# Order of the wide and narrow products within a tile of the feed-forward networks

## The chip, the cores and the metric

The kernel runs on one core of a Trainium2 chip. The metric is the device time of one execution in microseconds. Three runs of the kernel before gave 1494.68, 1495.36 and 1495.67 us, a median of 1495.36. The profile shown here is of another execution of the same kernel, which took 1495.12 us.

## The reference, cut to what matters

The program is two blocks in a row, on a sequence of 256 positions with 1024 features. Each block has two layers, and each layer is a token mixer followed by a feed-forward network. So there are four networks, numbered n = 0 to 3 in the kernel, and the change concerns these alone. All of them have this form:

```python
def conv_ffn(hn, w_in, conv_w, conv_b, w_out):
    a, u = jnp.split(hn @ w_in, 2, axis=-1)        # 1024 -> 2 x 2816
    a = depthwise_conv_of_width_3(a, conv_w) + conv_b
    return (act(a) * u) @ w_out                    # 2816 -> 1024
```

The arithmetic is float32, and the result has to agree with the reference to nearly that precision.

## The kernel before, in words

**Precision by splitting.** TensorE takes its operands in a 32-bit form of lower precision. The kernel therefore splits each float32 matrix into a high part and a low part, and adds three products: high weights by high activations, high weights by low activations, low weights by high activations. Weights are split on the way in: the DMA queue of SyncE brings a block of at most 2048 values per partition into one of four buffers `raw`, ScalarE rounds it into `w_hi` (three buffers, line 1055), VectorE subtracts to get `w_lo` (line 1440, in the place of `raw`). `PLAN` lists all 246 weight blocks in the order in which TensorE uses them.

**Two forms of the product.** In the mixers `gemm` (matmul at line 566) issues three products for each pair of a weight chunk and an activation chunk, each of 256 columns, or, where tokens are the output rows (the kinds v and uv), each of 512 columns. In the networks `gemm_halves` saves one: the high and the low activations of a chunk lie side by side in `x_two`, `xb_two` or `y_two`, 256 columns each. One product of 512 columns (line 591) multiplies the high weights by both, into the two halves of one PSUM bank. One product of 256 columns (line 595) multiplies the low weights by the high activations and adds to the first half. I call them **wide** and **narrow**. ScalarE and VectorE later add the two halves.

**Tiles.** A tile is one PSUM bank, that is 128 output features by 2 x 256 columns. An up block (`up_a` or `up_g`, 22 of them in a network) has two tiles with eight chunks each. The down projection has four groups of three blocks with 8, 8 and 6 chunks, and two tiles each, which accumulate over the three blocks. So a network has 44 up tiles and 16 + 8 down passes of 8 and 6 chunks, 352 + 176 = 528 wide and as many narrow products; the four networks have 2112 of each.

**Order.** Within a tile the chunks are taken two at a time: wide, wide, narrow, narrow, then the next two chunks. I call these four products a **round**. A tile of eight chunks has four rounds, one of six has three, and the four networks have 1056 rounds. The loop over `part` matters only in the first up block of a network, whose activations come in four pairs of chunks from the layer before: chunks 0 to 5 of both tiles come first, then 6 and 7 of both. There the wide product of a pair's first chunk waits for that pair (`todo`, filled by `BY_PAIR`, line 633). In the down blocks the first product of a block waits for the chunks of `y_two`.

TensorE signals `mm_done` once, at the end of a block. ScalarE and VectorE read PSUM after that, and the weight buffers are refilled after that. At the start of a block TensorE waits for its `w_lo` and for its banks to have been read.

TensorE loads a stationary operand of 128 x 128 for each product (the rows PEld of the profile); the load of the next product is issued while a product runs.

Of the kernel before, what the change touches and what calls it, by code (L numbers as in the profile page):

```python
# [14 lines left out]
P = 128  # L15
S = 256
# [25 lines left out]
BANK = 512  # L42
# [167 lines left out]
def two_blocks_kernel(nc, a):  # L210
    ctx = ExitStack()
    with ctx:
# [133 lines left out]
        def out_banks(b):  # L346
            at = (b.bank % 4) * BANK
            return (G if b.bank < 4 else A)[:, at:at + b.banks * BANK]
# [171 lines left out]
        def _(pe):  # L520
            me = Side(pe, None)
# [50 lines left out]
            def gemm_halves(i, both, chunks_at=()):  # L572

                b = PLAN[i]
                wh = w_hi[i % SPL][:, 0:b.used].rearrange("p (c n) -> p c n", c=b.kc)
                wl = w_lo[i % RAW][:, 0:b.used].rearrange("p (c n) -> p c n", c=b.kc)
                pe.wait_ge(w_lo_ready, i + 1)
                if b.freed:
                    pe.wait_ge(read_out, b.freed)
                todo = dict(chunks_at)  # L580
                dst, mm = out_banks(b), None
                parts = [range(b.kc)]
                if 6 in todo:
                    parts = [range(0, 6), range(6, 8)]
                for part in parts:
                    for off, _, pairs, c0, n, _ in b.tiles:
                        for k in part[::2]:
                            for wc, xc in pairs[k:k + 2]:
                                if xc in todo:
                                    me.take(*todo.pop(xc))  # L590
                                pe.matmul(dst[:, off:off + BANK], wh[:, wc, c0:c0 + P], both[:, xc, :, :],  # L591
                                          start=b.start and wc == 0, stop=b.stop and k + 2 == len(pairs),
                                          skip_group_check=True)
                            for wc, xc in pairs[k:k + 2]:
                                mm = pe.matmul(dst[:, off:off + S], wl[:, wc, c0:c0 + P], both[:, xc, 0, :], start=False,  # L595
                                               stop=b.stop and k + 2 == len(pairs), skip_group_check=True)
                me.give(mm, mm_done)

            def mean_square(chunks, outs):
# [35 lines left out]
            def ffn(n, between=()):  # L635
                i = first("up_a", n)
                both = x_two if n < 3 else xb_two
                for j in range(2 * PAIRS):
                    gemm_halves(i + j, both, BY_PAIR if j == 0 else ())
                    if j == 0:  # L640
                        norm()
                i += 2 * PAIRS
                for j in range(12):
                    wait = {0: {0: (y_ready, 4)}, 1: {8: (y_ready, 4)}, 2: {16: (y_ready, 3)}}.get(j, ())
                    gemm_halves(i + j, y_two, wait)
                    if j in between:
                        between[j]()
# [351 lines left out]
            for j in range(MH + 2):  # L999
# [15 lines left out]
                if j >= 2:  # L1015
# [6 lines left out]
                    if hd == 4:  # L1022
# [3 lines left out]
                              skip_group_check=True)  # L1026
                    mm = pe.matmul(A[:, o + P:o + S], v3[:, 1, hd * DH:(hd + 1) * DH], pm[:, S:S + P], start=False,
                                   stop=True, skip_group_check=True)
                    me.give(mm, pv_ready)
                if 1 <= j <= MH:  # L1030
                    me.take(prob_ready)
                    for k in range(3):
                        mm = pe.transpose(A[:, 2 * BANK + k * P:2 * BANK + (k + 1) * P], lm[:, (j - 1) % 2, k, :], ident)
# [1460 lines left out]
```

How the kernel before makes its waits and increments, by code:

```python
    def take(self, sem, events=1):  # L202
        self.taken[sem.name] = self.taken.get(sem.name, 0) + events
        self.eng.wait_ge(sem, self.taken[sem.name])
# [1 line left out]
    def settle(self):  # L206
        self.eng.wait_ge(*self.last)
# [221 lines left out]
        @block.sync  # L429
# [21 lines left out]
            def weights(i):  # L451
                b = PLAN[i]
                if i >= RAW:
                    sp.wait_ge(mm_done, i - RAW + 1)
                load(raw[i % RAW][:, 0:b.used],
                     a["weights"][OFFSETS[i] * P:OFFSETS[i + 1] * P].rearrange("(p n) -> p n", p=P), raw_in[i % RAW])
# [10 lines left out]
            def store_table(k):  # L467
                sp.wait_ge(tab_copied, k + 1)
                if k:
                    load(ctab_dram.rearrange("h p n -> p h n"), ctab[:, :, :], tab_out[k])
                else:
                    load(tab_dram.rearrange("h p n -> p h n"), tab.rearrange("p h r n -> p h (r n)"), tab_out[k])
# [1 line left out]
            def load_bias(c):  # L474
                if c == 0:
                    for s_ in tab_out:
                        sp.wait_ge(s_, 16)
                    sp.wait_ge(s5_kept, 1)
                rows, q, n = slice(NC * (c % 2), NC * (c % 2) + NC), c // 2, 2 * NC
                for k in range(CLASS):
# [15 lines left out]
                    load(s5_bc[:, :, :, :], a["s5_b"], s5b_in)  # L497
                if i == first("v", 1) + 1:
                    sp.wait_ge(v_made, 1)
                    load(v_dram, s5_made.rearrange("p r g c q n -> p (r g c q n)"), v_out)
# [475 lines left out]
            def head_read(hd):  # L976
                pe.wait_ge(pv_read, heads_before + hd + 1)
```

## Time and profile before

| | |
|---|---|
| median of three runs | 1495.36 us |
| the profiled execution | 1495.12 us |
| its span, first to last instruction | 1493.3 us |
| TensorE matmuls (PE) | 1475.4 us busy, 99% of the span |
| TensorE weight loads (PEld) | 1350.5 us, 90% |
| VectorE (DVE) | 1107.1 us, 74% |
| ScalarE (ACT) | 778.0 us, 52% |
| GpSimd (POOL) | 486.8 us, 33% |
| mean granted TensorE clock | 0.998 of full speed |

Matmuls are pipelined, so that the recorded durations of neighbours overlap. What a product costs is read from the distance between the starts of neighbours, not from its own duration. In the timeline each row gives the start, the length, the line and how many equal instructions in a row it stands for; the distance between two rows' starts, divided by the number of instructions between them, is the pace.

### The profile page before, as it was taken

The page shows a single profiled execution, that of the slowest core. Times are in us where ns is not written, and L with a number is a line of the kernel's source. Part 1 is how long each engine was busy: PE and PEld are TensorE (multiplying, and loading weights), DVE is VectorE, ACT ScalarE, POOL GpSimd, SP SyncE. Part 2 cuts the span into 40 slices and gives each one's busy share as a digit, 9 for nine tenths or more (in the row PEclk, how much of TensorE's full clock was granted, in tenths as well). Part 3 has the DMA queues.
Part 4 walks back from the last instruction along what each step waited for, and adds up shares of the span by engine and source line. Part 5 has one row for each costly group of instructions (what it writes and reads, how often), then busy time and mean ns, then how long its engine had stood idle before and what let it go on. Part 6 is the DMA issues. An engine that isn't in the chain of part 4 may idle for free.

```text
span 1493.3 us, 24840 instructions
## 1 busy us (share of the span) xinstructions
PE 1475.4 (99%) x10662; PEld 1350.5 (90%) x10662; DVE 1107.1 (74%) x1156; ACT 778.0 (52%) x888; POOL 486.8 (33%) x295
## 2 busy tenths in 40 slices
PE   9999999999999999999999999999999998999997
PEld 7999999888888999999888889989888898988886
DVE  7747666798787557666898667978987568689853
ACT  6433544665544334544766456356665445665632
POOL 3306200245698508000254744002454000135410
PEclk9999999999999999999999999999999999999999
DMA  7674344555566563366455444334545534355552
GB/s 280 227 213 182 128 180 173 191 180 193 183 212 239 174 250 142 142 236 251 171 196 195 159 163 163 143 113 169 197 178 181 196 128 144 141 174 194 190 183 78
DMA packets 48589, 270.01 MB, mean 181 GB/s; under 512 B 11488, under 2 KB 14816, under 8 KB 19552
## 3 DMA queue, kind: packets, MB, share of 16 engines
q1 hardware_dynamic: 48480, 268.43, 50.5%
q8 instruction: 84, 1.38, 0.4%
q14 instruction: 25, 0.20, 0.0%
HBM read 261.59 MB, written 6.82 MB: 180 GB/s over the span
## 4 chain that ended last, share of the span: by engine, by line
PE 95%; DVE 4%; ACT 1%; DMA 0%; issue 0%; SPq 0%; DVEq 0%; ACTq 0%
PE gemm L566 38%; PE gemm L591 22%; PE gemm L595 11%; PE aux L591 11%; PE aux L595 5%; DVE w_lo L1440 1%; PE aux L617 1%; PE aux L566 1%; PE gemm L676 1%; PE aux L793 0%; PE gemm L678 0%; PE aux L653 0%; PE aux L666 0%; PE gemm L993 0%; PE aux L658 0%; DMA raw<-in_weights 0%
## 5 line engine op out<-in xcount | busy, mean ns | idle before, releaser
L1440 DVE TENSOR_TENSOR w_lo<-raw,w_hi 128x2048 fp32r<-128x2048 f32 (+3 forms) x246 | 577.9, 2353 | 174.6 <-ACT w_hi L1055 173.1
L1055 ACT ACTIVATE w_hi<-raw 128x2048 fp32r<-128x2048 f32 (+3 forms) x246 | 457.0, 1858 | 309.2 <-PE gemm L566 180.7
L566 PE MATMUL gemm<-x_two,w_hi 128*128 128x256 f32 x1952 | 355.1, 284 | 0.0
L566 PEld LDWEIGHTS gemm<-x_two,w_hi 128*128 128x128 f32 x1952 | 303.5, 191 | 0.5
L566 PE MATMUL gemm<-x_two,w_lo 128*128 128x256 f32 x976 | 276.1, 283 | 0.0
L591 PE MATMUL gemm<-x_two,w_hi 128*128 128x512 f32 x672 | 211.6, 396 | 0.0
L2145 POOL TENSOR_TENSOR tmp<-tmp 128x512 f32<-128x512 f32 x24 | 39.8, 1658 | 475.6 <-ACT tmp L1082 462.5
L566 PEld LDWEIGHTS gemm<-x_two,w_lo 128*128 128x128 f32 x976 | 186.4, 191 | 0.0
L2267 POOL TENSOR_TENSOR cv<-cv,rstd 128x512 f32<-128x512 f32 x44 | 115.5, 2624 | 180.8 <-ACT cv L1135 180.8
L591 PE MATMUL gemm<-y_two,w_hi 128*128 128x512 f32 x528 | 166.3, 396 | 0.0
L595 PEld LDWEIGHTS gemm<-x_two,w_lo 128*128 128x128 f32 x672 | 126.2, 188 | 29.9
L2270 POOL TENSOR_TENSOR y_two<-cv,y_two 128x512 fp32r<-128x512 f32 x44 | 108.3, 2460 | 103.1 <-ACT y_two L1115 103.1
L595 PE MATMUL gemm<-x_two,w_lo 128*128 128x256 f32 x672 | 132.0, 278 | 0.0
L591 PE MATMUL aux<-x_two,w_hi 128*128 128x512 f32 x384 | 120.7, 396 | 0.0
L595 PEld LDWEIGHTS gemm<-y_two,w_lo 128*128 128x128 f32 x528 | 99.2, 188 | 23.5
L1535 DVE SCALAR_TENSOR_TENSOR cv<-ar,par,cv 128x255 f32<-128x255 f32 (+1 forms) x176 | 108.2, 655 | 6.2 <-ACT cv L1129 4.7
L595 PE MATMUL gemm<-y_two,w_lo 128*128 128x256 f32 x528 | 103.8, 278 | 0.0
L591 PEld LDWEIGHTS gemm<-x_two,w_hi 128*128 128x128 f32 x672 | 102.5, 189 | 0.2
L595 PEld LDWEIGHTS aux<-x_two,w_lo 128*128 128x128 f32 x384 | 72.1, 188 | 17.0
L591 PEld LDWEIGHTS gemm<-y_two,w_hi 128*128 128x128 f32 x528 | 80.4, 189 | 0.0
L1111 ACT ACTIVATE low<-gemm 128x512 f32<-128x512 f32 x56 | 33.4, 596 | 87.1 <-PE gemm L595 87.0
L595 PE MATMUL aux<-x_two,w_lo 128*128 128x256 f32 x384 | 75.5, 278 | 0.0
(382 smaller groups left out, 2659.5 us busy)
## 6 DMA issues: line engine op xcount, KB each, us to landing
raw<-in_weights SPq DMA_DIRECT2D x222, 1024.0 KB, 4.8
raw<-in_weights SPq DMA_DIRECT2D x16, 768.0 KB, 4.2
raw<-in_weights SPq DMA_DIRECT2D x8, 512.0 KB, 4.3
raw<-in_weights SPq DMA_DIRECT2D x4, 576.0 KB, 3.6
s_inputs<-s_made SPq DMA_DIRECT2D x1, 2048.0 KB, 8.8
s_outputs<-s_cw SPq DMA_DIRECT2D x1, 2048.0 KB, 11.9
s_v<-s_inputs SPq DMA_DIRECT2D x1, 2048.0 KB, 9.7
s_cw<-s_outputs SPq DMA_DIRECT2D x1, 2048.0 KB, 10.7
```

The source lines that it names most:

```text
L566: mm = pe.matmul(out, lhs, rhs, start=fresh and m == 0, stop=end and m == 2, skip_group_check=True)
L591: pe.matmul(dst[:, off:off + BANK], wh[:, wc, c0:c0 + P], both[:, xc, :, :], start=b.start and wc == 0, stop=b.stop and k + 2 == len(pairs ...
L595: mm = pe.matmul(dst[:, off:off + S], wl[:, wc, c0:c0 + P], both[:, xc, 0, :], start=False, stop=b.stop and k + 2 == len(pairs), skip_grou ...
L617: mm = pe.matmul(A[:, o:o + S], ones[:, :], by_class(src[:, c, :]) if classes else src[:, c, :], start=c == 0, stop=c == count - 1, skip_g ...
L676: pe.matmul(G[:, o:o + P], va[:, t, n], pt[:, t, :], start=t == 0, stop=False, skip_group_check=True)
L1055: me.give(act.activation(w_hi[i % SPL][:, 0:n], raw[i % RAW][:, 0:n], ACT.Copy), w_hi_ready)
L1111: me.give(act.activation(low[:, k % 2, :, :], halves_of(psum(i + k))[1], ACT.Copy), low_ready)
L1440: me.give(v.tensor_tensor(w_lo[i % RAW][:, 0:n], raw[i % RAW][:, 0:n], w_hi[i % SPL][:, 0:n].bitcast(F32), ALU.subtract), w_lo_ready)
L1535: ins = v.scalar_tensor_tensor(out=c[:, t, o0:o1], in0=x[:, t, o0 + sh:o1 + sh], scalar=vec(f"conv{k}.{n}", 2 * j + t), in1=c[:, t, o0:o1] ...
L2145: me.give(g.tensor_tensor(out, x, y, op), s)
L2267: me.give(g.tensor_tensor(c, c, scale, ALU.mult), act_scaled)
L2270: me.give(g.tensor_tensor(yl[:, 2 * j:2 * j + 2, :], c, yh[:, 2 * j:2 * j + 2, :].bitcast(F32), ALU.subtract), y_ready)
```

## The change

Within a tile (and within a part, where there are two) all wide products come first, then all narrow ones. The products themselves, their operands, their number, the waits and the signals stay. The waits of the first up block's wide products stay before the same products. `stop` now marks the last wide and the last narrow product of a group, where it marked the last two of each.

```diff
                 for part in parts:
                     for off, _, pairs, c0, n, _ in b.tiles:
-                        for k in part[::2]:
-                            for wc, xc in pairs[k:k + 2]:
-                                if xc in todo:
-                                    me.take(*todo.pop(xc))
-                                pe.matmul(dst[:, off:off + BANK], wh[:, wc, c0:c0 + P], both[:, xc, :, :],
-                                          start=b.start and wc == 0, stop=b.stop and k + 2 == len(pairs),
-                                          skip_group_check=True)
-                            for wc, xc in pairs[k:k + 2]:
-                                mm = pe.matmul(dst[:, off:off + S], wl[:, wc, c0:c0 + P], both[:, xc, 0, :], start=False,
-                                               stop=b.stop and k + 2 == len(pairs), skip_group_check=True)
+                        own = [pairs[k] for k in part]
+                        for wc, xc in own:
+                            if xc in todo:
+                                me.take(*todo.pop(xc))
+                            pe.matmul(dst[:, off:off + BANK], wh[:, wc, c0:c0 + P], both[:, xc, :, :],
+                                      start=b.start and wc == 0, stop=b.stop and wc == b.kc - 1, skip_group_check=True)
+                        for wc, xc in own:
+                            mm = pe.matmul(dst[:, off:off + S], wl[:, wc, c0:c0 + P], both[:, xc, 0, :], start=False,
+                                           stop=b.stop and wc == b.kc - 1, skip_group_check=True)
                 me.give(mm, mm_done)
```

## Rows read from the trace of the kernel before

**Rows 1.** The page: busy time of the engines, and the chain by line.

```profile
PE 1475.4 (99%) x10662; PEld 1350.5 (90%) x10662; DVE 1107.1 (74%) x1156; ACT 778.0 (52%) x888; POOL 486.8 (33%) x295
...
PE gemm L566 38%; PE gemm L591 22%; PE gemm L595 11%; PE aux L591 11%; PE aux L595 5%; DVE w_lo L1440 1%; PE aux L617 1%; PE aux L566 1%; PE gemm L676 1%; PE aux L793 0%; PE gemm L678 0%; PE aux L653 0%; PE aux L666 0%; PE gemm L993 0%; PE aux L658 0%; DMA raw<-in_weights 0%
```

**Rows 2.** Waits of PE, longest first: total us, times, longest us.

```profile
PE aux L968 <- DVE qr L2057: 2.8, 3, 1.1
```

**Rows 3.** Timeline of PE, rounds of network 0: start us, us, line, operands, count.

```profile
276.15 0.63 PE L591 MATMUL gemm<-x_two,w_hi 128*128 128x512 f32 x2
...
300.54 0.63 PE L591 MATMUL aux<-x_two,w_hi 128*128 128x512 f32 x2
301.01 0.39 PE L595 MATMUL aux<-x_two,w_lo 128*128 128x256 f32 x2
301.23 0.63 PE L591 MATMUL aux<-x_two,w_hi 128*128 128x512 f32 x2
...
449.62 0.63 PE L591 MATMUL gemm<-y_two,w_hi 128*128 128x512 f32 x2
```

**Rows 4.** Timeline of PE: from the last round into 48 products of 512 columns.

```profile
451.02 0.40 PE L566 MATMUL gemm<-w_hi,x_two 128*128 128x512 f32 x1
451.25 0.40 PE L566 MATMUL gemm<-w_lo,x_two 128*128 128x512 f32 x1
451.49 0.62 PE L566 MATMUL gemm<-w_hi,x_two 128*128 128x512 f32 x2
451.95 0.39 PE L566 MATMUL gemm<-w_lo,x_two 128*128 128x512 f32 x1
452.18 0.62 PE L566 MATMUL gemm<-w_hi,x_two 128*128 128x512 f32 x2
...
461.02 0.62 PE L566 MATMUL gemm<-w_hi,x_two 128*128 128x512 f32 x2
```

**Rows 5.** Timeline of PE: from products of 512 columns into products of 256, twice.

```profile
485.57 0.39 PE L566 MATMUL gemm<-w_hi,x_two 128*128 128x512 f32 x1
485.80 0.40 PE L566 MATMUL gemm<-x_two,w_hi 128*128 128x256 f32 x2
486.03 0.28 PE L566 MATMUL gemm<-x_two,w_lo 128*128 128x256 f32 x1
...
490.71 0.28 PE L566 MATMUL gemm<-x_two,w_lo 128*128 128x256 f32 x1
...
1228.64 0.39 PE L566 MATMUL gemm<-w_hi,xb_two 128*128 128x512 f32 x1
1228.86 0.40 PE L566 MATMUL gemm<-xb_two,w_hi 128*128 128x256 f32 x2
1229.10 0.28 PE L566 MATMUL gemm<-xb_two,w_lo 128*128 128x256 f32 x1
```

**Rows 6.** Timeline of PE: from many products of 256 columns into a wide one.

```profile
266.03 0.28 PE L566 MATMUL gemm<-ph,w_lo 128*128 128x256 f32 x1
266.15 0.63 PE L591 MATMUL aux<-x_two,w_hi 128*128 128x512 f32 x2
```

**Rows 7.** Timeline of DVE: a pair of activation chunks made for network 2.

```profile
1015.52 0.88 DVE L1463 SCALAR_TENSOR_TENSOR x_two<-h,par,x_two 128x256 fp32r<-128x256 f32 x2 [1.29 <-ACT x_two L1080]
```

**Rows 8.** Timeline of PE: start of network 2.

```profile
1016.22 0.63 PE L591 MATMUL aux<-x_two,w_hi 128*128 128x512 f32 x2
```

**Rows 9.** Windows: length, busy of PE, PEld, DVE, ACT, POOL (counts); clock, DMA share, GB/s.

```profile
50.00:60.00 10.00, 10.00 (x86) 10.00 (x85) 7.09 (x6) 3.95 (x3) 5.10 (x6) 1.00 0.66 225
300.00:310.00 10.00, 10.00 (x59) 8.71 (x58) 9.27 (x11) 6.56 (x9) 3.29 (x3) 1.00 0.54 190
```

**Rows 10.** Timeline of PE: products of 512 columns after a pause.

```profile
29.16 0.40 PE L566 MATMUL gemm<-w_lo,x_two 128*128 128x512 f32 x1
29.40 0.63 PE L566 MATMUL gemm<-w_hi,x_two 128*128 128x512 f32 x2
...
31.25 0.39 PE L566 MATMUL gemm<-w_lo,x_two 128*128 128x512 f32 x1
```

## The prediction, on record before the change was run

> **What bounds the kernel.** I read the page first, then the waits of PE, then the timeline of PE from start to start. The page says that TensorE's matmuls are busy for 99% of the span, and that the chain which ends last runs through lines 566, 591 and 595 [rows 1]. The waits agree: the longest sum for which PE waited on one instruction is 2.8 us, on a line outside the networks [rows 2]. So the time is a sum of distances between the starts of neighbouring products, and an order can only matter by changing these distances. The granted clock is 1.00 both in a stretch of products of 256 columns and in the networks [rows 9]; that is the level of 2.4 GHz, and nothing in the change gives PE idle time.
>
> In the networks the pace is that of a round. Network 0 has 264 rounds; the one that starts at 276.15 is the fourteenth and the one at 449.62 the last but one, so 249 rounds took 173.47 us, or 0.6967 us each [rows 3]. All 1056 rounds cost 735.7 us, about half of the span. Inside a round two wide products take 0.47 us (300.54 to 301.01) and two narrow ones 0.22 to 0.23, that is some 0.233 and 0.115 each.
>
> The trace also holds long runs of one width, which the changed order comes near. Products of 512 columns in a row: from 452.18 to 461.02 there are 39, in 8.84 us, so 0.2267 each [rows 4]. Products of 256 in a row: from 486.03 to 490.71 there are 39, in 4.68 us, so 0.1200 each [rows 5]. Two of each would make 0.6933, less than a round by 0.0033. So wide products are cheaper alone than in a round, narrow ones dearer, and the two nearly cancel. The reader should see that neither half may be used without the other.
>
> **The change, part by part.** It removes and adds no product, load, wait or signal. It changes only which product stands next to which. A tile of eight chunks has now one switch from wide to narrow and one back, where it had four and four.
>
> *A run of wide products* does not fall to 0.2267 at once. After the last round of network 0 come products of 512 columns: the five from 451.02 to 452.18 took 1.16 us where five at the even pace take 1.133, so the entry costs 0.027 us; then the even pace holds [rows 4]. After a long run of 256 columns a wide product and its successor take 0.47 us, the same as at an ordinary entry [rows 6], so I use 0.027 for it too. A run of six or eight wide products is long enough to pay all of it.
>
> *A run of narrow products* gains a little at its entry. From the last product of 512 columns to the third of 256 it is 0.46 us in both places where the trace has such a switch, where the even paces give 0.2267 + 2 x 0.1200 = 0.4667: so -0.007 us [rows 5]. From there on it is 0.1200 each. The step from the last narrow product to the next wide one is 0.12 us too [rows 6].
>
> *The sum.* A tile of eight: 8 x 0.3467 = 2.773, and 0.027 - 0.007 = 0.020 for the two entries, in all 2.793. Before, four rounds: 2.787. So +0.0067 us. A tile of six: 2.080 + 0.020 = 2.100 against three rounds, 2.090: +0.010. Of tiles of eight there are 232 (168 in the up blocks, 64 in the down blocks). Forty runs have six chunks: 32 in the down blocks, and the first part of both tiles in the four first up blocks. The second parts of those have two chunks, and their order does not change. 232 x 0.0067 + 40 x 0.010 = 1.55 + 0.40 = **+1.95 us**. The starts in the timeline are rounded to 0.01 us, which leaves the entries uncertain by about 0.01 a tile: 272 x 0.01 = 2.7 us to either side.
>
> *The waits of the first up block.* The first tile now reaches chunk 4 after four wide products (0.93 us) and not after two rounds (1.39 us). The tightest case in which the pair can be seen is network 2: the third pair is ready at 1015.52 + 0.88 = 1016.40 [rows 7], the network starts at 1016.22 [rows 8], and the product that needs it starts at 1017.15. There is 0.75 us to spare, so I cost this at nothing. Without that cover it would be the lateness itself, four times at most. The last pair is awaited after part one of both tiles, whose length changes by 0.02 us.
>
> *Other engines.* The signal at the end of a block stays there, so the weight buffers and PSUM banks come free as before, and the DMA queue, ScalarE and VectorE find the same schedule, stretched by about a tenth of a per cent. The high weights are no longer read after the last wide product of a block, but nothing is told of that, so nothing can start on it.
>
> The profiled execution took 1495.12 us, its span is 1493.3. With +1.95 it would be 1497.1. The median of the runs is 0.24 above it, and I forecast for that: **1497.3 us**. Three runs differ by 0.07%; what a measurement of this kernel can tell from no change is about 0.2%, 3.0 us here.
>
> **The rivals.**
>
> *No entries (faster).* If products took the even pace of their width from the first one on, a tile of eight would fall to 2.773, by 0.0133, and one of six by 0.010: 232 x 0.0133 + 40 x 0.010 = -3.5 us, 1491.9. For it: the entry into 256 columns costs nothing [rows 5]. Against: the entry into 512 columns is plainly there [rows 4], and after a pause it lasts longer still: the nine products from 29.16 to 31.25 take 0.232 each [rows 10]. Chance 0.13.
>
> *Narrow runs slow, wide runs not faster (slower).* In a round the weight load after a long wide product has time to spare; in a run of narrow products there is none: PEld is busy for 10.00 of 10.00 us in a stretch of 256 columns, and for 8.71 in the networks [rows 9]. If the narrow products fall to 0.1200, as they do there, and eight wide ones are too short a run to leave 0.233, a tile of eight costs 8 x 0.353 = 2.827 (+0.040) and one of six 2.120 (+0.030): 9.3 + 1.2 = +10.5 us, 1505.9. For it: after a pause the wide pace takes nine products to settle [rows 10]. Against: after rounds it takes five [rows 4], and after the even pace of 256 columns the start looks the same [rows 6]. It decides once a tile costs 0.011 us more than now (3.0 / 272), that is if the entries cost 0.024 and not 0.020; halfway between this and my forecast is already measurable. Chance 0.14. [...]
>
> *The order is free.* The extra 0.0033 us of a round may come from something other than the switches, the operands for instance: wide products take `x_two` as the moving operand where the runs of 512 columns take the weights [rows 3, 4]. Then the networks keep 735.7 us, and the time is 1495.4. Against: at 451.02 the pace of the round goes over into the even one within one kind of operand. Chance 0.18. [...]
>
> That the order would not be followed on the chip is no rival: in all rows products start in the order of the program.
>
> **How the numbers follow.** Forecast 0.55, order free 0.18, slower 0.14, faster 0.13. By the rounding above my forecast reaches from 1494.6 to 1500.0; with the free order and the faster rival, the range is 1491.5 to 1500.0, and it leaves out the slower one and a little more. Faster by over 0.2% (below 1492.4) is the faster rival: 0.13. Slower by over 0.2% (above 1498.3) is the slower rival and the upper edge of my forecast: 0.14 + 0.06 = 0.20. Within 0.2%: 0.67.
>
> **What would show it.** In the changed profile a tile of eight wide and eight narrow products should take 2.79 us from its first wide start to the next tile's. The first five wide products should take 1.16 us, the last ones 0.227 each, and narrow products 0.120 from the third on. Each network's stretch should be longer by about 0.5 us, with the stretches of line 566 as before. The forecast is wrong if wide products stay at 0.233 to the end of the run (slower), start at 0.227 (faster), or narrow ones stay at 0.115 through the run, which none of the runs here does. A new wait of PE in front of a wide product in a network's first block would be a mistake of mine about the activations.

## The result, and the profile after

Over 20 runs each, the changed kernel takes 1497.53 us (1496.55 to 1499.13) and the kernel before 1495.56 (1494.68 to 1496.63). The ratio is 1.0013, with a 95% interval from 1.0007 to 1.0019: slower by 1.97 us, too little to count by the bound of 0.2%, but clear of zero over so many runs. The forecast was +1.95, no change that can be measured, with 1497.3 us. That the two agree to 0.02 us is luck: the interval of the ratio reaches from +1.0 to +2.8 us.

The page of the changed kernel reads almost as before [rows 1]. TensorE is still the bound and the chain still runs through the same three lines; line 594 is now what line 595 was.

```profile
PE 1476.8 (99%) x10662; PEld 1356.9 (91%) x10662; DVE 1110.7 (74%) x1156; ACT 777.7 (52%) x888; POOL 481.8 (32%) x295
...
PE gemm L566 38%; PE gemm L591 22%; PE gemm L594 11%; PE aux L591 11%; PE aux L594 5%; DVE w_lo L1439 1%; PE aux L616 1%; PE aux L566 1%; PE gemm L675 1%; PE aux L792 0%; PE gemm L677 0%; PE aux L652 0%; PE aux L665 0%; PE gemm L992 0%; PE aux L657 0%; ACT w_hi L1054 0%
```

The time shows only in the timeline of PE. These rows of network 0 stand against [rows 3]. Columns are the start in us, the length, the line, the operands and the count; the rows at 275.08 and 301.38 are from narrower windows, which cut a run of eight.

```profile
265.75 1.55 PE L591 MATMUL aux<-x_two,w_hi 128*128 128x512 f32 x6
267.14 0.88 PE L594 MATMUL aux<-x_two,w_lo 128*128 128x256 f32 x6
267.85 1.55 PE L591 MATMUL aux<-x_two,w_hi 128*128 128x512 f32 x6
...
275.08 1.09 PE L591 MATMUL gemm<-x_two,w_hi 128*128 128x512 f32 x4
...
300.22 2.00 PE L591 MATMUL aux<-x_two,w_hi 128*128 128x512 f32 x8
302.06 1.11 PE L594 MATMUL aux<-x_two,w_lo 128*128 128x256 f32 x8
303.01 2.00 PE L591 MATMUL aux<-x_two,w_hi 128*128 128x512 f32 x8
...
301.38 0.39 PE L591 MATMUL aux<-x_two,w_hi 128*128 128x512 f32 x1
...
386.81 2.00 PE L591 MATMUL aux<-x_two,w_hi 128*128 128x512 f32 x8
...
451.10 0.40 PE L566 MATMUL gemm<-w_hi,x_two 128*128 128x512 f32 x1
```

From 275.08, where the second tile of the second up block starts, to 386.81, where the last up tile starts, are 40 tiles of eight, 111.73 us or 2.7933 each, where four rounds took 2.787. Of a tile, eight wide products take 1.84 us (300.22 to 302.06) and eight narrow ones 0.95. The first five wide products take 1.16 us (300.22 to 301.38): the entry of [rows 4] again. One by one, as the median over the runs of eight in this trace, they take 0.233, 0.236, 0.228, 0.233 and 0.231 us and the rest 0.227; the narrow ones take 0.113, 0.119 and then 0.120. A run of six and six, 265.75 to 267.85, takes 2.10. From its first wide product to the mixer's first product at 451.10 network 0 lasts 185.35 us; before it was 451.02 - 266.15 = 184.87 [rows 4, 6]. That is +0.48, where the sum gives 58 x 0.0067 + 10 x 0.010 = 0.49 for a network. Networks 2 and 3 grew by 0.49 each as well. Network 1, in whose down projection other products stand between the blocks, grew by 0.38 only (192.75 to 193.13), so that the four together grew by 1.84 us.

The profiled execution's span grew by only 1.4 us, 1493.3 to 1494.7, because in it the first network happened to begin 0.40 us sooner, at 265.75 and not 266.15; the change touches nothing before that point.

### The profile page after: what moved, and what is told of

Same layout as the page of the kernel before. It is cut to its first block, busy times and chain, and to the rows that moved or that the text cites. A ratio compares the mean times of both kernels' runs of the same rounds, so it can differ in the third digit from the quotient of the medians.

```text
span 1494.7 us, 24840 instructions
## 1 busy us (share of the span) xinstructions
PE 1476.8 (99%) x10662; PEld 1356.9 (91%) x10662; DVE 1110.7 (74%) x1156; ACT 777.7 (52%) x888; POOL 481.8 (32%) x295
## 4 chain that ended last, share of the span: by engine, by line
PE 95%; DVE 4%; ACT 1%; DMA 0%; issue 0%; SPq 0%; DVEq 0%; ACTq 0%
PE gemm L566 38%; PE gemm L591 22%; PE gemm L594 11%; PE aux L591 11%; PE aux L594 5%; DVE w_lo L1439 1%; PE aux L616 1%; PE aux L566 1%; PE gemm L675 1%; PE aux L792 0%; PE gemm L677 0%; PE aux L652 0%; PE aux L665 0%; PE gemm L992 0%; PE aux L657 0%; ACT w_hi L1054 0%
## 5 line engine op out<-in xcount | busy, mean ns | idle before, releaser
L566 PEld LDWEIGHTS gemm<-x_two,w_hi 128*128 128x128 f32 x1952 | 303.5, 191 | 0.5
L566 PE MATMUL gemm<-x_two,w_lo 128*128 128x256 f32 x976 | 276.1, 283 | 0.0
L566 PEld LDWEIGHTS gemm<-x_two,w_lo 128*128 128x128 f32 x976 | 186.4, 191 | 0.0
L591 PE MATMUL gemm<-x_two,w_hi 128*128 128x512 f32 x672 | 168.8, 393 | 0.0
L591 PEld LDWEIGHTS gemm<-x_two,w_hi 128*128 128x128 f32 x672 | 121.1, 189 | 21.8
L591 PE MATMUL gemm<-y_two,w_hi 128*128 128x512 f32 x528 | 133.8, 393 | 0.0
L594 PEld LDWEIGHTS gemm<-x_two,w_lo 128*128 128x128 f32 x672 | 91.7, 190 | 6.6
L591 PE MATMUL aux<-x_two,w_hi 128*128 128x512 f32 x384 | 97.3, 393 | 0.0
L594 PE MATMUL gemm<-x_two,w_lo 128*128 128x256 f32 x672 | 93.7, 282 | 0.0
L591 PEld LDWEIGHTS aux<-x_two,w_hi 128*128 128x128 f32 x384 | 68.6, 189 | 11.9
L594 PEld LDWEIGHTS gemm<-y_two,w_lo 128*128 128x128 f32 x528 | 72.8, 190 | 5.7
L594 PE MATMUL gemm<-y_two,w_lo 128*128 128x256 f32 x528 | 74.5, 282 | 0.0
L566 PE MATMUL gemm<-w_hi,x_two 128*128 128x512 f32 (+1 forms) x256 | 73.8, 369 | 0.8 <-DVE w_lo L1696 0.4
```

What stands on the lines that cost most here:

```text
L566: mm = pe.matmul(out, lhs, rhs, start=fresh and m == 0, stop=end and m == 2, skip_group_check=True)
```

## The experiments

The theory to be tested, called the **entry theory** in the expectations: the networks take the even paces, 0.2267 for a wide and 0.1200 us for a narrow product, whatever their order, and on top of them each run of one width pays or gains a fixed amount while it settles. Against it stood three others: each switch of width has one fixed price; the entry belongs to the start of a tile, that is a new bank; or it belongs to the change between high and low weights. The first of these is already hard to hold, since the changed kernel has fewer switches and is slower, but it could be mixed with something else. All kernels below differ only in `gemm_halves`, and all have the `stop` marks of the changed kernel.

**Runs of four.** The order of the kernel before with four in place of two:

```diff
-                        for k in part[::2]:
-                            for wc, xc in pairs[k:k + 2]:
+                        for k in part[::4]:
+                            own = pairs[k:min(k + 4, part[-1] + 1)]
+                            for wc, xc in own:
...
-                            for wc, xc in pairs[k:k + 2]:
+                            for wc, xc in own:
```

> Runs of four wide and four narrow (six chunks: four, then two). Entry theory: the four wide cost 0.234 + 0.236 + 0.228 + 0.232 = 0.930 (even: 0.907), the four narrow 0.113 + 0.119 + 0.120 + 0.120 = 0.472 (even: 0.480), so 0.0155 above even for each group of four, twice a tile: 464 x 0.0155 + 40 x 0.019 = 7.9 us above even, 4.4 us over the kernel before (ratio 1.003) and 2.4 over the changed kernel: the slowest order of all, though it stands between the two. Rival, one fixed price for each switch: half as many switches as before, 1.8 us under it, 0.9988. Rival, the entry belongs to the start of a tile: between the two kernels, 1.000 to 1.0013.

Measured: 1500.06 us against 1495.40, ratio 1.0030 (1.0019 to 1.0042). The timeline of PE:

```profile
300.82 0.64 PE L596 MATMUL gemm<-x_two,w_lo 128*128 128x256 f32 x4
301.30 1.09 PE L592 MATMUL aux<-x_two,w_hi 128*128 128x512 f32 x4
302.23 0.63 PE L596 MATMUL aux<-x_two,w_lo 128*128 128x256 f32 x4
302.70 1.09 PE L592 MATMUL aux<-x_two,w_hi 128*128 128x512 f32 x4
```

Four wide products take 0.93 us and four narrow 0.47 to 0.48, 1.40 a group, as summed beforehand. This order lies between the kernel before and the changed one and is slower than both, so the cost does not go one way with the number of switches.

**Runs of three.** The same with three, made after the runs of one shown further down:

> Runs of three (eight chunks: three, three, two). Entry theory: three wide cost 0.234 + 0.236 + 0.228 = 0.698 (even: 0.680), three narrow 0.352 (even: 0.360): 0.010 above even for a group of three and 0.0033 for one of two, so a tile of eight 0.0233 against 0.0133 now, one of six 0.020 against 0.010: 272 x 0.010 = 2.7 us over the kernel before, ratio 1.0018, between the orders with runs of two and of four. If a short run may settle in a cycle of its own, as runs of one did, it can lie off this by up to 0.0067 a pair, 14 us, to either side of nothing.

Measured: 1498.15 us against 1495.60, ratio 1.0018 (1.0009 to 1.0027), as the entry theory has it. Each kernel against its own runs of the kernel before, runs of two, three, four and eight stand at 0, +2.6, +4.7 and +2.0 us.

**Runs of sixteen.** All wide products of a block, then all narrow ones (the edit against the changed kernel):

```diff
                 for part in parts:
                     for off, _, pairs, c0, n, _ in b.tiles:
-                        own = [pairs[k] for k in part]
-                        for wc, xc in own:
+                        for wc, xc in [pairs[k] for k in part]:
...
                             pe.matmul(dst[:, off:off + BANK], wh[:, wc, c0:c0 + P], both[:, xc, :, :],
...
-                        for wc, xc in own:
+                    for off, _, pairs, c0, n, _ in b.tiles:
+                        for wc, xc in [pairs[k] for k in part]:
                             mm = pe.matmul(dst[:, off:off + S], wl[:, wc, c0:c0 + P], both[:, xc, 0, :], start=False,
```

> Within a block all wide products of both tiles, then all narrow ones: runs of sixteen (twelve in the blocks of six). Entry theory: 0.020 once a block and not once a tile, 136 x 0.020 + 0.1 = 2.8 us above even, 0.7 us under the kernel before (0.9995), 2.7 under the changed one. In the trace the wide products of the second tile should start at 0.227 though they go to a new bank. Rival, the entry belongs to the start of a tile: as the changed kernel, 1.0013. Rival, one price for each switch: 136 x 0.0033 = 0.5 us above even, 3.1 us under the kernel before, 0.998.

Measured: 1494.71 us against 1495.40, ratio 0.9995 (0.9986 to 1.0004). That is not told apart from the kernel before, but it leaves out both rivals, 1.0013 and 0.998. The timeline of PE:

```profile
302.11 3.82 PE L590 MATMUL aux<-x_two,w_hi 128*128 128x512 f32 x16
305.77 0.40 PE L594 MATMUL aux<-x_two,w_lo 128*128 128x256 f32 x2
```

The sixteen wide products of two tiles take 3.66 us, 16 x 0.2267 + 0.03: the second tile pays no entry of its own.

**Runs of 32.** Every second block of a network takes its narrow products first, so that runs go across the border of two blocks (the edit against the kernel before):

```diff
+                flip = (i - first("up_a", b.n)) % 2
                 for part in parts:
...
+                    for narrow in (flip, 1 - flip):
+                        for off, _, pairs, c0, n, _ in b.tiles:
+                            for wc, xc in [pairs[k] for k in part]:
...
+                                fresh = b.start and wc == 0 and narrow == flip
```

> As the order by blocks, but every second block of a network takes its narrow products first, so that runs of 32 of one width result. Entry theory: 0.020 once in two blocks, 68 x 0.020 + 0.1 = 1.5 us above even, 2.0 us under the kernel before, 0.9987 (0.998 to 0.9995). Entry at the start of a tile: 1.0013. One price for each switch: 0.2 us above even, 3.3 under, 0.9978.

Measured: 1493.37 us against 1495.40, ratio 0.9988 (0.9979 to 0.9996). Its timeline of PE shows the whole theory in five rows:

```profile
296.76 3.82 PE L597 MATMUL gemm<-x_two,w_hi 128*128 128x512 f32 x16
300.41 3.79 PE L597 MATMUL aux<-x_two,w_hi 128*128 128x512 f32 x16
304.04 2.08 PE L594 MATMUL aux<-x_two,w_lo 128*128 128x256 f32 x16
305.95 2.08 PE L594 MATMUL gemm<-x_two,w_lo 128*128 128x256 f32 x16
307.87 3.36 PE L597 MATMUL gemm<-x_two,w_hi 128*128 128x512 f32 x14
```

The 32 wide products take 7.28 us (296.76 to 304.04), 32 x 0.2267 + 0.027. The second sixteen, in another pair of banks and another block, take 3.63, which is the even pace with nothing on top: so neither a new bank nor a new block costs an entry, and a fixed entry at each tile's start is ruled out. The 32 narrow products take 3.83, which is 32 x 0.1200 - 0.01.

**All products 512 wide.** The changed kernel with the narrow products made wide:

```diff
-                            mm = pe.matmul(dst[:, off:off + S], wl[:, wc, c0:c0 + P], both[:, xc, 0, :], start=False,
+                            mm = pe.matmul(dst[:, off:off + BANK], wl[:, wc, c0:c0 + P], both[:, xc, :, :], start=False,
```

> The changed kernel, but the narrow products are made 512 columns wide as well: the low weights also multiply the low activations, which adds the product of the two low parts that the kernel otherwise leaves out. Entry theory, the entry belongs to the change of width: every product of the networks takes 0.2267, a tile of eight 16 x 0.2267 = 3.627, the networks 4224 x 0.2267 = 957.4 where rounds took 735.7: 1717 us in all, and no distance above 0.228 at the start of a run. Rival, the entry belongs to the change between high and low weights: five slow products at the start of each tile as now, 272 x 0.027 = 7.3 us more, 1724.

Measured in one execution: 1717.5 us. The timeline of PE at the first tile, and later:

```profile
266.46 1.55 PE L591 MATMUL aux<-x_two,w_hi 128*128 128x512 f32 x6
267.85 0.39 PE L594 MATMUL aux<-x_two,w_lo 128*128 128x512 f32 x1
...
300.01 1.98 PE L591 MATMUL gemm<-x_two,w_hi 128*128 128x512 f32 x8
301.82 1.98 PE L594 MATMUL gemm<-x_two,w_lo 128*128 128x512 f32 x8
303.63 1.98 PE L591 MATMUL gemm<-x_two,w_hi 128*128 128x512 f32 x8
305.45 1.98 PE L594 MATMUL gemm<-x_two,w_lo 128*128 128x512 f32 x8
307.26 1.07 PE L591 MATMUL gemm<-x_two,w_hi 128*128 128x512 f32 x4
```

From 300.01 to 307.26 there are 32 products in 7.25 us, 0.2266 each, through four changes between high and low weights. Where the network follows the 256-column products of the mixer, the first six take 1.39 (266.46 to 267.85) and not 1.36: the entry is still there. So it goes with the change of width. Whether it is the columns that are read or those that are written stays open, since both change together.

**The marks alone.** The order of the kernel before with the `stop` marks of the changed kernel:

> The order of the kernel before, with the stop marks of the changed one (on the last wide and the last narrow product alone). Entry theory: the marks are worth nothing, ratio 1.000 to 1.0005, rounds of 0.6967. Rival, the marks make part of the 2 us: 1.0005 to 1.0013.

Measured: 1495.23 us against 1495.60, ratio 1.0000 (0.9992 to 1.0009). No cost of the marks can be seen.

**Runs of one.** Wide and narrow in turn:

> Wide and narrow alternate one by one. Entry theory: only the first product after each switch is paid, 0.234 for the wide and 0.114 for the narrow, 0.348 a pair where the even paces give 0.3467; 2112 x 0.0013 = 2.8 us above even paces, against 3.5 in rounds of two: about 0.7 us under the kernel before, 0.9995 of it (between 0.998 and 1.001, since no row shows runs of one). Rival, each switch has one fixed price, the 0.0033 of a round: twice as many switches, 2112 x 0.0033 = 7.0 us above even, so 3.5 us over the kernel before, 1.0023. Rival, the entry belongs to the start of a tile: as before or less, 1.000.

Measured: 1505.58 us (1502.56 to 1506.18) against 1495.40, ratio 1.0065 (1.0052 to 1.0077). All three expectations missed. The profiled execution, at 1502.56, shows two paces in one program. The timeline of PE in network 0 and in network 2:

```profile
266.95 0.40 PE L592 MATMUL aux<-x_two,w_hi 128*128 128x512 f32 x1
...
268.01 0.40 PE L592 MATMUL aux<-x_two,w_hi 128*128 128x512 f32 x1
...
272.64 1.02 PE L618 MATMUL aux<-tmp,ones 128*128 128x256 f32 x4
273.31 0.59 PE L592 MATMUL gemm<-x_two,w_hi 128*128 128x512 f32 x1
...
299.85 0.39 PE L592 MATMUL gemm<-x_two,w_hi 128*128 128x512 f32 x1
300.08 0.28 PE L596 MATMUL gemm<-x_two,w_lo 128*128 128x256 f32 x1
...
302.97 0.39 PE L592 MATMUL aux<-x_two,w_hi 128*128 128x512 f32 x1
...
1029.89 0.40 PE L592 MATMUL gemm<-x_two,w_hi 128*128 128x512 f32 x1
1030.13 0.28 PE L596 MATMUL gemm<-x_two,w_lo 128*128 128x256 f32 x1
1030.24 0.40 PE L592 MATMUL gemm<-x_two,w_hi 128*128 128x512 f32 x1
...
1032.01 0.40 PE L592 MATMUL gemm<-x_two,w_hi 128*128 128x512 f32 x1
```

From 299.85 to 302.97 in network 0 nine pairs take 3.12 us, 0.3467 each, the even pace with no entry at all. In network 2 six pairs take 2.12, 0.3533 each. So the entry theory, with its 0.348, does not hold for runs of one at either pace. The slow pace is a cycle of three pairs, of 0.350, 0.361 and 0.349 us in the trace. Network 0 begins with it too: the first three pairs take 1.06 us (266.95 to 268.01), and the fast pace is there only after its first block and the four products of line 618 that follow. The whole of network 0, from its first wide product at 266.95 to the mixer's at 451.00, lasts 184.05 us. If all four went at the slower one, 2112 x 0.3533 = 746.2 against 735.7 would give 1505.9, and with one of them at the even pace 1502.4; the five times go from 1502.56 to 1506.18. Only the execution at 1502.56 was profiled.

**Runs of one, again.** The same program, to see whether the pace belongs to the network:

> The order with runs of one once more, the same program. In its first profile network 0 went at 0.3467 a pair and networks 2 and 3 at 0.3533. Theory: one order has two steady cycles, and how a network is entered picks one; so each of networks 0, 2 and 3 lasts about 184.05 or about 187.4 us, and the time is 1505.9 less 3.5 for each network at the even pace: if all are slow, 1505.9. Rival, the slower pace belongs to networks 2 and 3 themselves: again 184.05 and twice 187.4, and 1502.5 us.

Measured in one execution: 1505.0 us, 0.9 under the 1505.9 for four slow networks. Now network 0 goes at the slow pace too:

```profile
265.93 0.40 PE L592 MATMUL aux<-x_two,w_hi 128*128 128x512 f32 x1
266.16 0.28 PE L596 MATMUL aux<-x_two,w_lo 128*128 128x256 f32 x1
...
453.35 0.40 PE L566 MATMUL gemm<-w_hi,x_two 128*128 128x512 f32 x1
```

It lasts 453.35 - 265.93 = 187.42 us, as networks 2 and 3 do in both executions. So the pace does not belong to the network. Nor is it picked where a network is entered, as the expectation had it: all four networks begin at the slow pace in both executions. Network 1 shows where it changes. In this execution its down projection has, between products of other lines:

```profile
847.21 0.40 PE L592 MATMUL gemm<-y_two,w_hi 128*128 128x512 f32 x1
...
850.68 0.39 PE L592 MATMUL gemm<-y_two,w_hi 128*128 128x512 f32 x1
...
852.66 0.40 PE L592 MATMUL gemm<-y_two,w_hi 128*128 128x512 f32 x1
...
857.60 0.40 PE L592 MATMUL gemm<-y_two,w_hi 128*128 128x512 f32 x1
```

Ten pairs take 3.47 us, 0.347 each, and after the next interruption fourteen take 4.94, 0.353 each. In both traces a stretch without other products keeps one pace, through the 33 blocks after the first in networks 0, 2 and 3, and every change of pace has such products beside it. One order thus has two steady cycles, and the changes come with interruptions. What decides which cycle follows, the runs don't settle.

## Why the prediction was right

**What bounds the kernel**: right. The largest sum of waits of PE on one instruction is the same 2.8 us outside the networks in the orders with runs of two, three, four, eight, sixteen and 32 [rows 2], and every difference was found in the distances between products.

**The sum**: right term by term. The tile of eight was to take 2.793 and took 2.7933; the run of six 2.100 and 2.10; five wide products at the entry 1.16 and 1.16; networks 0, 2 and 3 were to grow by 0.49 and grew by 0.49. Network 1 is the exception, with 0.38: the sum took it for a network like the others, though other products stand between the blocks of its down projection. The entries, read from switches between the mixers and the networks, carry over to the networks: the orders with runs of sixteen and 32 show the same two sums, +0.027 and -0.007, and those with runs of three and four the part of them that falls into three or four products.

**The waits of the first up block**: right. In each of the four networks the six wide products of the first tile take 1.39 us, no longer than the entry makes them. In network 2, the tightest case, they start here:

```profile
1016.69 1.55 PE L591 MATMUL aux<-x_two,w_hi 128*128 128x512 f32 x6
1018.08 0.88 PE L594 MATMUL aux<-x_two,w_lo 128*128 128x256 f32 x6
```

**The rivals.** No entries: the five products in 1.16 us refute it. Narrow runs slow and wide ones not faster: half of it happened, since a run of eight narrow products took 0.95 us, almost all at 0.1200; but the wide ones paid most of it back from the sixth on. Its reason, the weight loads, does not sort the kernels: they are busy for 1350.5 us before and 1356.9 after, but for the same 1356.9 with runs of 32, the fastest order, and for 1355.6 with runs of four, the slowest of those with runs of two and more. The order is free: refuted by the spread of 0, +4.7 and -2.0 us for runs of two, four and 32.

**Where the argument was weaker than it looked.** The forecast took it for granted that an order has one steady cycle. For runs of eight that held: in network 0 all tiles from 275.08 on repeat. For runs of one it did not, and the same method missed there by some 11 us (1494.7 expected, 1505.58 measured). That the changed order has one cycle was not known beforehand; in this the forecast was lucky.

The order with runs of 32 beats both kernels, by 2.0 us against the one before; with the even paces throughout it would be 3.5.

## What to carry to other kernels

Where TensorE is the bound, read the cost of a product from start to start, in long runs of one shape and across the switches between shapes, and sum it for the new order; the recorded durations of single products do not give it. Mixing products of 512 and 256 columns cost a little here, and not in proportion to the number of switches: of the runs tried (two, three, four, eight, sixteen and 32) those of 32 are best, those of four the worst, and rounds of two are nearly as good as runs of sixteen. An order with single products in turn should be timed several times, since one program can run at more than one pace.

## What the runs showed that was not expected

A wide product in a settled run takes 0.2267 us, and after a change of width it takes five products to get there; a narrow one needs two and gains in them. An order of single products in turn has two steady paces, 0.3467 and 0.3533 us a pair. Each of them held until other products came between, and they can differ between executions of one program (184.05 and 187.42 us for network 0). The granted clock was 0.997 to 0.999 of full speed in all these runs, and 1.00 in a stretch of either pace (300 to 310 us and 1030 to 1040 us of the first execution with runs of one), so it is not the clock. What ties the distance of two products to those before them was not found.
